# Second layer of a one-tile core: query projection in the gate stage's last gap, weight pieces at a new pace, selection over more steps, and a tail in halves

### What does this kernel compute?

```python
def hybrid_layer(h, p, ...):
    u = rms_norm(h, norm_g) @ w_in
    (a_q, a_k, a_v, a_gate, i_q, i_k, i_w, r_q, r_k, r_v, r_gate) = split_cols(u)
    q, k = rms_norm(a_q, q_norm_g), rms_norm(a_k, k_norm_g)
    attn = dsa_attention(q, i_q, i_w, k, v, i_k, pos)   # scores, top 256 keys of each query, softmax over them
    ret, r_new = retention(r_q, r_k, r_v, state, pos)   # rotary, chunk products, running state
    mixed = concat(attn * silu(a_gate), rms_norm(ret) * silu(r_gate))
    h = h + mixed @ w_out
    gate = sigmoid(rms_norm(h, ple_norm_g) @ ple_gate)
    h = h + gate * (p @ ple_proj)
```

### What was edited?

It touches the gate stage's last step and the solo block.

- Gate stage: VectorE does the two `hidden_low` of the last tile ahead of the rest of its last step (`halves_of`). TensorE does the whole of `aq` between the keys of the last tile but one and those of the last, after a wait for all pieces and for the bank. The solo block no longer has it.
- Scoring: two quarters of `rk0` go ahead of `REL`; `rv0` and half of `rk1` stand beside it. `rk0` takes a bank of the other ring. `DEC 0` comes two steps earlier.
- Atoms: 73 instead of 76. The rounds lie over 50, the selection over the next 8 (was 5), 9 lie in the loop over heads (was 14), and 3 are kept for the end.
- Pieces: 44 of the 60 (was 36) are done by the end of the selection. From piece 44 on, all 16 are GpSimd's (`all_from`), and they end with the loop. Before, VectorE had 8 of them, and the last four stood behind the loop.
- `EXP` of a late head stands one step earlier.
- End: `OUT 1 0` goes behind `MIX`; `OUT 1 1` goes behind `MT` and ahead of the wait for its halves. The square of the norm and its scaling go by halves. `PP` moves from the loop over heads to behind the last `OUT`, with its copies (`PPC`) behind `TC`, into two banks that are free there.

```diff
             def pool_has(n):
-                return n >= shared_from and (n - shared_from) % every == 0
+                return n >= shared_from and (n - shared_from) % every == 0 or all_from is not None and n >= all_from
...
+                        def halves_of(u):
+                            for j in range(2):
+                                hidden_low(dve, use["T", u, j], at(u), 4 * j, H_SCALE, 2 * u + j, P)
+
                         for s in range(n_all + 3):
+                            if s == n_all:
+                                halves_of(s - 1)
...
-                            if 1 <= s <= n_all:
-                                for j in range(2):
-                                    hidden_low(dve, use["T", s - 1, j], at(s - 1), 4 * j, H_SCALE, 2 * (s - 1) + j, P)
+                            if 1 <= s < n_all:
+                                halves_of(s - 1)
...
+                        if solo:
+                            w, b = use["kvi", n_all - 1], first_use(1, 1)
+                            pe.wait_ge(w.freed, w.n + 1)
+                            for split, count in split_to(n_pieces):
+                                pe.wait_ge(S(split), count)
+                            projection(layer, b, own[0], 2, P).then_inc(b.filled, 1)
                         keys(n_all - 1)
...
-                load_piece, high, low, low_pool, split_to, n_pieces = splitter(layer, later_loads, stages, shared_from=0, every=2)
+                load_piece, high, low, low_pool, split_to, n_pieces = splitter(layer, later_loads, stages, shared_from=0, every=2, all_from=6 * KT - 4)
...
-                order += [("PJ", "aq", q) for q in range(4)]
-                order += [("IQ",), ("IQT",), ("IQC",), ("QSQ",), ("QSS",)]
-                beside = {1: [("QF",)], 2: [("QHI",)], 3: [("QLO",)], 4: [("DEC", 0), ("QT",)], 5: [("QTC",)]}
+                order += [("IQ",), ("PJ", "rk0", 0), ("PJ", "rk0", 1), ("IQT",), ("IQC",), ("QSQ",), ("QSS",)]
+                first = [("rk0", 2), ("rk0", 3)] + [("rv0", q) for q in range(4)] + [("rk1", 0), ("rk1", 1)]
+                beside = {1: [("QF",)], 2: [("QHI",), ("DEC", 0)], 3: [("QLO",)], 4: [("QT",)], 5: [("QTC",), ("RVC", 0)]}
...
-                atom(("O",), ("OSQ",), ("MSS",), ("PP", 0))
-                atom(("PP", 1), ("M1",))
-                atom(("U", last_tile))
-                atom(("MTR",), ("MTRC",), ("ST", last_tile))
+                atom(("O",), ("OSQ",), ("MSS",))
+                atom(("M1",), ("U", last_tile))
+                atom(("ST", last_tile), ("MTR",), ("MTRC",))
...
-                SEARCHED, CHOSEN = len(atoms) * 52 // 76, len(atoms) * 57 // 76
+                KEPT = 3
+
+                SEARCHED, CHOSEN = len(atoms) * 50 // 73, len(atoms) * 58 // 73
...
                         if used_atoms <= CHOSEN:
-                            pieces_to(IH + (ready_at["PLE"] - IH) * used_atoms // CHOSEN)
+                            pieces_to(IH + (ready_at[9] - IH) * used_atoms // CHOSEN)
                         elif used_atoms > OWN_DONE:
-                            pieces_to(ready_at["PLE"] + (n_pieces - ready_at["PLE"]) * (used_atoms - OWN_DONE) // (len(atoms) - OWN_DONE))
+                            pieces_to(ready_at[9] + (n_pieces - ready_at[9]) * (used_atoms - OWN_DONE) // (len(atoms) - KEPT - OWN_DONE))
...
+                pieces_to(n_pieces)
                 order += [("MIX",)]
-                while used_atoms < len(atoms):
+                while used_atoms < len(atoms) - 1:
                     next_atom()
-                pieces_to(n_pieces)
-                order += [("MT",), ("MTC",)]
-                order += [("OUT", 0, 2), ("OUT", 0, 3), ("ADD", 0), ("OUT", 1, 2), ("OUT", 1, 3), ("ADD", 1), ("NORM",)]
-                order += [("T", 0), ("TC", 0), ("T", 1), ("TC", 1)]
+                order += [("MT",)]
+                next_atom()
+                order += [("MTC",)]
+                order += [("OUT", 0, 2), ("OUT", 0, 3), ("ADD", 0), ("SQUARE", 0), ("OUT", 1, 2), ("OUT", 1, 3), ("ADD", 1), ("SQUARE", 1), ("NORM",)]
+                order += [("PP", 0), ("PP", 1), ("T", 0), ("TC", 0), ("T", 1), ("TC", 1), ("PPC", 0), ("PPC", 1)]
```

64 lines of the change are left out of this document (40 added, 24 removed).

### What did one profiled run look like?

The page is one execution under the profiler, slowest core; times in us unless marked ns, Lnnn a source line. Parts: engine busy times, 40 slices in busy tenths (PEclk is TensorE's granted clock), DMA queues, the critical chain, the costliest instruction groups (busy, mean ns, idle before and its releaser), DMA issues. The chain is left out here.

```text
span 1104.9 us, 16362 instructions; the slowest of 8 cores (34.0 to 1104.9 us)
## 1 busy us (share of the span) xinstructions
PE 944.8 (86%) x5844; PEld 524.7 (47%) x5844; DVE 741.6 (67%) x1485; ACT 548.6 (50%) x1037; POOL 400.3 (36%) x556
## 2 busy tenths in 40 slices
PE   4779978998999999869888889887999689997965
PEld 3544433443555555535555555443555334453632
DVE  3866877677988878568787775425566557558661
ACT  5736755972333334155665655324334347773641
POOL 1840003623444444333222322003334428873450
PEclk8989998999999999979999999899999889998988
DMA  6521112421000001042323222118343123230230
GB/s 209 170 70 68 68 49 76 147 91 49 11 20 10 20 15 53 1 149 86 115 85 106 97 93 87 58 50 267 110 133 108 34 87 98 84 106 29 96 115 23
DMA packets 52826, 92.28 MB, mean 84 GB/s; under 512 B 8448, under 2 KB 18176, under 8 KB 52736
## 3 DMA queue, kind: packets, MB, share of 16 engines
q1 hardware_dynamic: 52320, 91.06, 25.5%
q10 hardware_dynamic: 416, 0.09, 0.0%
HBM read 74.35 MB, written 16.78 MB: 82 GB/s over the span
## 5 line engine op out<-in xcount | busy, mean ns | idle before, releaser
L378 PE MATMUL PS<-W,H 128*128 128x512 f16 (+1 forms) x2280 | 508.9, 379 | 29.6 <-DVE U L2241 10.6
L378 PEld LDWEIGHTS PS<-W,H 128*128 128x128 f16 x2280 | 222.4, 99 | 272.9 <-issue 14.2
L1739 PE MATMUL PS<-W,H 128*128 128x512 f16 x576 | 137.2, 395 | 6.8 <-DVE H L397 5.1
L350 ACT ACTIVATE W<-U,cols 128x512 f16<-128x512 f32 (+1 forms) x168 | 114.7, 707 | 16.2 <-DMA U<-w_chunks 10.4
L364 POOL TENSOR_SCALAR U<-U,cols 128x512 f32<-128x512 f32 (+1 forms) x76 | 63.1, 831 | 136.4 <-ACT W L350 134.7
L1142 DVE TENSOR_SCALAR_CACHE_REDUCE KIT<-SC,cand,rank 128x384 bf16<-128x384 f32 (+1 forms) x124 | 107.8, 870 | 3.1
L366 POOL TENSOR_TENSOR W<-U,W 128x512 f16<-128x512 f32 x80 | 102.6, 1282 | 6.7
L357 DVE SCALAR_TENSOR_TENSOR W<-U,cols,W 128x512 f16<-128x512 f32 (+1 forms) x96 | 86.0, 912 | 14.2 <-ACT W L350 13.9
L1739 PEld LDWEIGHTS PS<-W,H 128*128 128x128 f16 x576 | 57.4, 101 | 77.1 <-issue 12.4
L3065 DVE SCALAR_TENSOR_TENSOR U<-PS,U 128x512 f16<-128x512 f32 (+3 forms) x96 | 53.2, 555 | 50.7 <-ACT U L2944 49.8
L2944 ACT ACTIVATE U<-PS 128x512 f16<-128x512 f32 (+3 forms) x96 | 46.9, 489 | 71.6 <-PE PS L3112 71.6
(11 more groups left out here) (287 smaller groups left out, 1451.9 us busy)
## 6 DMA issues: line engine op xcount, KB each, us to landing
U<-w_chunks SPq DMA_DIRECT2D x176, 256.0 KB, 3.3
U<-x_prompt SPq DMA_DIRECT2D x16, 512.0 KB, 4.0
p_spill<-U SPq DMA_DIRECT2D x8, 512.0 KB, 4.3
h_spill<-U SPq DMA_DIRECT2D x8, 512.0 KB, 2.8
U<-h_spill SPq DMA_DIRECT2D x8, 512.0 KB, 4.9
KIT<-p_spill SPq DMA_DIRECT2D x8, 512.0 KB, 6.2
U<-w_kvi SPq DMA_DIRECT2D x16, 164.0 KB, 4.4
q_spill<-U SPq DMA_DIRECT2D x8, 256.0 KB, 3.3
```

The lines of the kernel that those rows point to most:

```text
L350: nc.scalar.activation(hi, stage, ACT.Copy, scale=gain).then_inc(S("whi"), 1)
L378: last = nc.tensor.matmul(b.ap[0:r, 0:w], H16[:, x, k, here], slot[:, y, k, 0:w], start=k == 0 and x + y == 0, stop=k == KT - 1 and x == 1)
L1739: last = nc.tensor.matmul(b.ap, H16[:, x, k, here], slot[:, y, k, :], start=starts and k == ks[0] and x + y == 0, stop=stops and k == ks[- ...
```

### How long did it take before?

| what | value |
|---|---|
| median of 3 runs (lowest, highest) | 1109.5 us (1107.81, 1109.95) |
| the profiled execution's own time | 1106.57 us |
| its span on core 0, the slowest | 1104.9 us |
| TensorE busy in that span | 944.8 us (86%) |
| VectorE, ScalarE, GpSimd busy | 741.6, 548.6, 400.3 us |

### What was predicted before the run?

Core 0 ends last; its search is bound by TensorE's matmuls, other stages by waits and low clock. Gains of 7.5 + 7.4 + 2.9 + 6.0 = 23.8 us off 1109.5 give 1085.7, say 1086 us (forecast 1082 to 1090, range 1077 to 1098).

### Did it help?

Run time went down by 1.6%.

The changed kernel takes 1092.76 us (median of 4 runs, 1089.4 to 1105.76); the kernel before took 1109.72 beside it. The ratio is 0.9838, with a 95% interval of 0.981 to 0.9867: faster by 1.6%, where the forecast was 2.1% (1086). The measured time lies inside the range. The highest of the four times belongs to an execution in which cores 0 and 1 had a lower granted clock (0.941 and 0.931), and the ratio leaves it out.

The account below looks back on a forecast made before the run.

Parts of the forecast that it names:

- Gate end: Last tile's keys and values to first REL: wait and low clock gone, REL at 885.7 for 896.39, gain 10.7 us.
- Rival C: Gate stage: aq doesn't fit its 4.21 us gap, all behind comes 3 to 5 us later, 1090 us; chance 0.06.
- a sign of being wrong: Gate end: the forecast is wrong if the solo block starts later than 884, or the loop takes as long as before.
- Search: From U 1 to the threshold: found at 982.9 for 994.02, with 2.0 us gained at TQ and 0.9 us charged.
- the `TQ` wait: In the search, TensorE's wait ahead of TQ: falls from 2.21 to 0.2 us, since REBASE now stands behind TQ.
- Selection: Threshold to first maximum: 15.3 us for 12.35, with a third low part, ST 6 and DEC 7; QK 1 gains 7.5.
- Loop: Loop over heads, QK 1 to last V: 42.2 us for 49.6 by GpSimd, 41.8 by TensorE; gain 7.4 us.
- Rival B: Loop and selection better throughout: GpSimd's pieces at 2.0 us, piece 59 no hindrance; 1077 to 1082 us; chance 0.17.
- To the attention half's `OUT`: From last V: 9.0 us for 11.9, as ScalarE copies MT only after piece 59's high part; gain 2.9 us.
- End: OUT 0 2 to the end of GATE: 20.7 us for 26.7, by a shorter wait and full clock; gain 6.0 us.
- Rival A: Search: GpSimd holds it, U waits for rotations all along; 1089 to 1098 us, say 1094; chance 0.17.
- The sign that was named for rounds that bind: Search: ending past 985 with TensorE waiting for DEC would mean that rounds, not matmuls, set its time.

Follow-up runs that it names:

- the two runs on the gate stage: Kernel before with the early last hidden_low pair and aq's move: 1103.65 us, ratio 0.9905; with the early pair only: 1105.71 us, ratio 0.9954.
- the old pace: Changed kernel with 36 instead of 44 weight pieces done by the end of the selection: 1106.58 us, ratio 0.9956 to the kernel before.

### Why was the prediction right, and which of its steps were not?

**Gate end: right to 0.1 us**, 10.7 of gain, and for the reasons given: the pair's wait gone, the gap filled, the clock kept. `aq` held the last keys up by the 2.2 us forecast (copied by 880.10, transposed from 882.29), and the two runs on the gate stage put the move at 4.5 us all the same. Rival C, that it doesn't fit, is out. The solo block's first matmul stands at 884.50, beyond the 884 that was named as a sign of being wrong; but counted from G it is at the sum's 881.4, so this sign was set too close for a time of day.

**Scoring to `U 1`:** 9.3 us for 10.0.

**Search: the step that failed.** The threshold was put 62.4 us behind `U 1`; it took 66.5, and 63.5 before. Two parts of it were wrong.

First, the `TQ` wait, put at 0.2 us for 2.21. The text laid it to VectorE, which was rebasing the scores then. The rebase did lengthen the rotation: without it beside, the rotation took 1.4 us less. But the rotation began 1.2 us later, behind three weight pieces in a row for two before, so `TQ` came 27.4 us behind `U 1`, 27.6 before, where 25.6 were forecast. That is 1.9 us. How much of the time ahead of `TQ` shows as a wait says little: it is 1.07 and 0.87 us in two other profiles with the same order up to there, and 0.26 at the old pace, where TensorE itself came late, with `TQ` 0.05 us behind the rotation in all of them.

Second, from `TQ` on: 39.07 us, 35.95 before, where 0.9 more was charged in all. By the run at the old pace 2.2 of these 3.1 us are the four more pieces of that stretch. With them `REBASE` ends 5.2 us behind `TQ` (a low part stands ahead of it, and it takes 3.9 us for 2.9), without them 3.5, and only with them does `U 3` wait for ScalarE. But this wait alone is not the price: with the selection in five quarters `REBASE` ends 3.5 us behind `TQ` too, `U 3` has no wait, one more piece lies in the stretch, and it takes 39.18 us. From `U 5`, behind which TensorE waits for nothing, to the threshold it is 8.4 us there, 6.8 in the changed kernel and 5.2 before. So ScalarE and VectorE, which do the rounds, set part of the search's end. The last 0.9 us is what else lies there now, one more round and `REBASE`, for which ScalarE idles 6.0 to 7.0 us instead of 2.9, since on VectorE it now stands behind the decay that waits for the query's rotation. This is read from the traces and wasn't tried by an edit. So the failed terms are two: `REBASE` behind `TQ` was booked as a gain of 2.0 us, with nothing for what it does to the rounds, and brought 0.1; and the eight pieces were charged 0.9 us and cost more than 2.

**Selection: 16.7 us for 15.3.** The instructions were counted rightly, and `ST 6` and `DEC 7` cost what was charged. The term that was off is the low parts: two were in the 12.35 us with 1.4, and 0.8 was added for the third, but the three took 3.6. `QK 1` thus gained 1.9 us instead of 7.5: 0.7 from `U 1`, 4.1 from the search, 0.7 (1.4 less what had been put behind it) from the selection.

**Loop: 8.6 us of gain for 7.4.** GpSimd's first eight pieces ran at 1.9 to 2.1 us each, not 2.3, when VectorE had none (1028.56 to 1030.48 and on), and didn't hold `U 7`: the last of them ended as the sum that GpSimd was to work on next (`MSS`) came from VectorE, at 1043.8, and behind GpSimd's 1.3 us VectorE still had two low parts of `P` ahead of `M1`. Rival B had the pieces' price about right, and the rest of its case didn't come.

**To the attention half's `OUT`: 10.1 us for 9.0** (a gain of 1.8 us), and for another reason. ScalarE didn't hold `MTC` for piece 59's load (its copy waited 3.74 us for TensorE). The time is the wait of 2.23 us for the low half of the retention half behind `ST 7`, and behind it 18 matmuls in 5.75 us, the first 3.9 us of them at a granted clock of 0.55 to 0.58, where 48 take 10.52 at 1.00.

**End: 4.8 us of gain for 6.0.** The wait is as shown above, `GATE` at full clock. Alone, the same edit gained 0.4 us at the end by the landmarks.

From `QK 1` on these terms are worth less than they look. The second profile of the changed kernel has the same `QK 1`, within 0.1 us, and then a gain of 6.5 us in the loop, 4.2 to `OUT 0 2` and 3.0 in the end, where the first has 8.6, 1.8 and 4.8. So the agreement of a single term there with the forecast is in part luck; the sum of the three, 13.7 or 15.2 for 16.3, is what can be compared.

The sum missed 6.7 us of 23.8, 4.1 of it in the search; the range reached far enough to hold that. Rival A foresaw nearly the size, but not the cause: between `U 1` and the threshold TensorE waits for a rotation once, at `TQ`, not all along. The sign that was named for rounds that bind, a search past 985 with TensorE waiting for `DEC`, came by half: the threshold is at 990.84 (987.7 with G where it was before), and TensorE's other wait is for ScalarE. The rule of the Trainium skill, SBUF — State Buffer, section Who interferes with whom, that was cited for A has a second half that bears on the selection: a VectorE `tensor_scalar` in a two-port mode and GpSimd lock each other out, and whichever was issued first keeps the shared ports for its whole length. The two rows of L1194 above agree, 1.75 us when second and 0.68 when first.

### What carries over to other kernels?

A gain ahead of a chain of steps on one engine reaches the end only as far as that chain is left alone: put matmuls into the wait behind it, but hold the vector work that they bring with them until the chain is through. Work that stands in front of a late input may be nearly free where it stands; before moving it behind, follow what hangs on it, buffers and loads included. Look at what the *releaser* of a wait was doing and whether it was idle before, and where a row names none, compare the ends of everything that the instruction reads. And profile a kernel twice before pricing a term: here two profiles agree within 0.1 us at the threshold and at `QK 1`, and differ by 2 us behind it.
